# Order of VectorE's evictions, the engine of the masks, a matmul split and the place of local attention in a two-layer trunk

**Profiler page.** One profiled execution on the slowest core, in us unless ns is written; L12 is line 12 of the kernel. 1 busy time (PEld: TensorE's weight loads), 2 busy tenths in 40 slices (PEclk: granted clock), 3 DMA queues, 4 the chain that ended last, 5 costly groups with the idle time before them and its releaser, 6 DMA issues.

```text
span 2110.5 us, 42089 instructions; the slowest of 8 cores (2100.7 to 2110.5 us)
## 1 busy us (share of the span) xinstructions
PE 1927.1 (91%) x12516; PEld 932.7 (44%) x12744; DVE 1147.5 (54%) x2122; ACT 841.2 (40%) x1276; POOL 664.1 (31%) x641
## 2 busy tenths in 40 slices
PE   2778889988899999999998998998889999999997
PEld 1334444444444444444443345444444444444443
DVE  2567665666555344443566876576665543443343
ACT  2655455656454111111335654565655411111110
POOL 1565201010124444444455430010002433333334
PEclk9899999999999999999999999999999999999999
DMA  9846621010144434253541044101012421213112
GB/s 182 198 86 104 103 51 41 2 41 2 41 87 94 75 62 80 46 90 57 125 134 47 21 80 82 41 2 41 2 41 57 95 41 24 57 21 61 21 70 90
DMA packets 36944, 136.94 MB, mean 65 GB/s; under 512 B 4864, under 2 KB 4992, under 8 KB 29568
## 3 DMA queue, kind: packets, MB, share of 16 engines
q0 software_dynamic: 21936, 85.11, 24.4%
q1 hardware_dynamic: 14800, 49.13, 6.7%
HBM read 202.00 MB, written 17.32 MB: 104 GB/s over the span
## 4 chain that ended last, share of the span: by engine, by line
PE 79%; issue 6%; DVE 6%; ACT 3%; DMA 3%; POOL 2%; DVEq 0%; POOLq 0%; ACTq 0%; SPq 0%; another core or an unknown queue 0%
PE PS L1025 21%; PE PS L1017 20%; PE PS L990 10%; PE PS L897 5%; PE PS L1007 5%; PE PS L998 4%; PE PS L963 4%; PE PS L940 3%; DMA SB<-w_ada 2%; PE PS L917 2%; PE PS L884 1%; PE PS L903 1%; ACT SB L1112 1%; DVE PS L1326 1%; PE PS L973 1%
## 5 line engine op out<-in xcount | busy, mean ns | idle before, releaser
L1483 POOL TENSOR_TENSOR SB<-SB 128x512 f32<-128x512 f32 x320 | 407.1, 1273 | 1081.4 <-DVE SB L1401 1077.5
L1025 PE MATMUL PS<-SB 128*128 128x512 bf16 x2005 | 478.1, 379 | 4.3 <-DVE SB L1407 1.8
L1017 PE MATMUL PS<-SB 128*128 128x512 bf16 x2000 | 476.4, 379 | 2.8
L1125 ACT ACTIVATE SB<-PS 128x512 f32<-128x512 f32 x256 | 152.5, 597 | 673.9 <-PE PS L1017 671.9
L1112 ACT ACTIVATE SB<-PS 128x1024 bf16<-128x1024 f32 (+3 forms) x382 | 329.2, 914 | 174.1 <-PE PS L940 116.1
L1407 DVE SCALAR_TENSOR_TENSOR SB<-PS,SB 128x512 bf16<-128x512 f32 x256 | 176.8, 691 | 407.0 <-ACT SB L1125 407.0
L1401 DVE TENSOR_TENSOR SB<-PS,SB 128x512 f32<-128x512 f32 x320 | 220.6, 690 | 160.7 <-PE PS L1025 108.8
L1025 PEld LDWEIGHTS PS<-SB 128*128 128x128 bf16 x2048 | 199.9, 98 | 244.4 <-issue 4.7
L1017 PEld LDWEIGHTS PS<-SB 128*128 128x128 bf16 x2048 | 196.2, 98 | 229.2 <-issue 0.2
L990 PE MATMUL PS<-SB 128*128 128x512 bf16 x990 | 237.7, 380 | 7.1 <-DVE SB L1366 2.3
L897 PE MATMUL PS<-SB 128*128 128x512 bf16 x796 | 213.5, 390 | 6.1 <-ACT SB L1079 2.9
(11 more groups left out here) (113 smaller groups left out, 1629.6 us busy)
## 6 DMA issues: line engine op xcount, KB each, us to landing
SB<-x SPq DMA_DIRECT2D x32, 512.0 KB, 7.1
SB<-w_up POOLq DMA_DIRECT2D x16, 1024.0 KB, 9.4
SB<-w_down POOLq DMA_DIRECT2D x16, 1024.0 KB, 9.1
SB<-w_ada POOLq DMA_DIRECT2D x24, 512.0 KB, 7.8
SB<-w_ada POOLq DMA_DIRECT2D x48, 256.0 KB, 4.0
SB<-w_kvq POOLq DMA_DIRECT2D x8, 1024.0 KB, 11.2
SB<-w_gate POOLq DMA_DIRECT2D x8, 1024.0 KB, 9.7
xsp<-SB SPq DMA_DIRECT2D x16, 512.0 KB, 2.9
```

Of the source, the lines that this page charges most:

```text
L1017: ins = e.matmul(ps(it.t.b, 512), w[:, k, fc:fc + 128], h[:, k], start=k == 0, stop=k == 7)
L1025: ins = e.matmul(ps(it.t.b, 512), u[:, f, it.tq * 128:(it.tq + 1) * 128], w[:, f], start=f == 0, stop=f == 7)
L1483: e.tensor_tensor(out=xh, in0=xh, in1=yt(it.n), op=ALU.add).then_inc(sem['xadd'], 1)
```

**Starting point.**

| | us |
|---|---|
| time, median of 3 (2111.20 to 2113.89) | 2113.83 |
| the profiled execution: own time / span | 2112.04 / 2110.5 |
| TensorE busy | 1927.1 (91%) |
| VectorE busy | 1147.5 (54%) |
| ScalarE busy | 841.2 (40%) |
| GpSimd busy | 664.1 (31%) |
| TensorE busy in 200 to 600, the attention of layer 0 and what leads to it | 359.7 of 400 |
| TensorE busy in 700 to 1000, the MLP of layer 0 | 298.2 of 300 |

**Task.**

```python
h = adaln(rms_norm(x, g_mix), sh1, sc1)
q_a, k_a, v_a, q_b, k_b, v_b, gate_a, gate_b = split(h @ w_in)
# q, k of both kinds: RMS norm per head, then rotary
y_a = swa_attention(q_a, k_a, v_a, sinks) @ w_o_swa      # window 128, a sink per head
y_b = moba_attention(q_b, k_b, v_b) @ w_o_moba           # blocks of 256, own + best 3 past ones
mixed = sigmoid(gate_a) * y_a + sigmoid(gate_b) * y_b
x = x + gt1 * (mixed @ w_out)
h = adaln(rms_norm(x, g_mlp), sh2, sc2)
x = x + gt2 * (square(relu(h @ w_up)) @ w_down)
```

**Change tried.**

- Masks of `mb` groups move from VectorE to GpSimd, with a semaphore of their own; masks of `sw` groups stay.
- Where an oproj or cout item stands just ahead of the PV of an `mb` group of stretch 2 or 3, VectorE does that eviction after the group's block accumulation.
- Each of the four `sw` groups of a stretch stands in front of one head pair.
- The eight matmuls of a projection are parted 5:3 instead of 4:4 around the norm matmul of the projection before.
- The norms of the next layer start one step later in the MLP.
- The last residual addition moves from GpSimd to VectorE, and the last two half rows of the last tile are stored each by itself.

```diff
         def groups(s):
-            out = []
+            out, win = [], []
             for tq in range(4):
...
-                out.append(dict(kind='sw', ...
+                win.append(dict(kind='sw', ...
             for p in range(4):
+                out.append(win[p])
                 nch = 4 * s + 4
...
-                st['m'] = nxt('mask') + 1 if (g['kind'] == 'sw' or st['diag']) else None
+                st['m'] = nxt('mask_' + g['kind']) + 1 if (g['kind'] == 'sw' or st['diag']) else None
...
             if g.get('blk') is not None:
+                held = P[-2] if P[-2].k in ('oproj', 'cout') and P[-2] is not state.get('held') else None
                 add('att_blk', l=l, s=s, p=last['p'], blk=g['blk'], n=nxt('blk'), pv=last['n'] + 1,
                     mul=nxt('blm') if 0 < g['blk'] <= 2 * s else None)
+                if held is not None:
+                    held.late = True
+                    state['held'] = held
+                    add('held', of=held)
...
+            if (l, g, s) == (L - 1, 3, 3) and i >= 6:
+                add('store_half', s=s, tq=3, hf=i % 2, xadd=n + 1)
-            if g == 3 and i % 2 == 1:
+            elif g == 3 and i % 2 == 1:
...
-            if l + 1 < L and pi in (101, 109, 117):
-                queue.append(norm_steps(l + 1, 1, (pi - 101) // 8, all8))
+            if l + 1 < L and pi in (102, 110, 118):
+                queue.append(norm_steps(l + 1, 1, (pi - 102) // 8, all8))
...
                     # TensorE, qk1
-                    for k in range(4 * it.half, 4 * it.half + 4):
+                    for k in ((0, 1, 2, 3, 4), (5, 6, 7))[it.half]:
...
                     # TensorE, att_pv
-                            e.wait_ge(sem['pmask'], s_['m'])
+                            e.wait_ge(sem['pmask' if it.kind == 'sw' else 'pmskb'], s_['m'])
...
         # VectorE
             for it in plan:
+                if it.late:
+                    continue
+                if it.k == 'held':
+                    it = it.of
...
                 # down, after the product with the gate
+                    if it.n == totals['y'] - 1:
+                        xh = xt(it.s, it.tq)[:, 512:1024]
+                        e.wait_ge(sem['ytmp'], it.n + 1)
+                        e.wait_ge(sem['xadd'], it.n)
+                        e.tensor_tensor(out=xh, in0=xh, in1=yt(it.n), op=ALU.add).then_inc(sem['xadd'], 1)
...
         # GpSimd
+                elif it.k == 'att_mask' and it.kind == 'mb':
+                    for s_ in it.steps:
+                        if s_['m'] is None:
+                            continue
+                        e.wait_ge(sem['pexp'], s_['n'] + 1)
+                        p_, q0 = Pb(s_['n']), s_['q0']
+                        e.tensor_tensor(out=p_[:, :, q0:q0 + 128], in0=p_[:, :, q0:q0 + 128], in1=_bc(mL, 1, 2),
+                                        op=ALU.mult).then_inc(sem['pmskb'], 1)
...
                 elif it.k in ('cout', 'down'):
+                    if it.k == 'down' and it.n == totals['y'] - 1:
+                        continue
```

More of the change, by code:

```diff
@@ L90 @@
     mul: object = None
+    late: object = None
+    of: object = None
 class Tile:
@@ L444, in groups @@
                 ch = [i - 1, i] if i > 0 else [i]
-                out.append(dict(kind='sw', steps=[dict(c=c, tq=tq, first=c == ch[0], start=c == ch[0], stop=c == ch[-1],
+                win.append(dict(kind='sw', steps=[dict(c=c, tq=tq, first=c == ch[0], start=c == ch[0], stop=c == ch[-1],
                                                        last=c == ch[-1], q0=0, diag=c == i) for c in ch]))
             for p in range(4):
+                out.append(win[p])
                 nch = 4 * s + 4
@@ L660 @@
         + ['ss', 'vt', 'rstd', 'xn', 'xnp', 'hd', 'hda', 'ad', 'adx', 'adaf', 'sqq', 'rsq', 'xnq', 'tq', 'zs', 'qkd',
-           'km', 'vd0', 'vd', 'pexp', 'pmask', 'pv', 'accr', 'accd', 'atd', 'gcp', 'gbs', 'gbd', 'blm', 'blkd', 'tanh', 'mst', 'mx',
+           'km', 'vd0', 'vd', 'pexp', 'pmask', 'pmskb', 'pv', 'accr', 'accd', 'atd', 'gcp', 'gbs', 'gbd', 'blm', 'blkd', 'tanh', 'mst', 'mx',
            'ytmp', 'xadd', 'sqd', 'ud', 'ini', 'inip', 'silu', 'esk', 'rop', 'sin', 'ones',
@@ L1296, in _ @@
                             sem['vd'], 1)
-                elif it.k == 'att_mask':
+                elif it.k == 'att_mask' and it.kind == 'sw':
                     for s_ in it.steps:
-                        if s_['m'] is None:
-                            continue
                         e.wait_ge(sem['pexp'], s_['n'] + 1)
[L1302 to L1310, removed]
+                        p8 = Pb(s_['n']).rearrange('p a (b t) -> p (a b) t', t=128)
+                        e.tensor_tensor(out=p8, in0=p8, in1=_bc(mL if s_['diag'] else mU, 1, 8),
+                                        op=ALU.mult).then_inc(sem['pmask'], 1)
                 elif it.k == 'att_blk':
@@ L1541, in _ @@
                     e.dma_start(out=out_d[t * 128:(t + 1) * 128], in_=xt(it.s, it.tq)).then_inc(sem['d_out'], 16)
+                elif it.k == 'store_half':
+                    e.wait_ge(sem['xadd'], it.xadd)
+                    t, c = it.s * 4 + it.tq, slice(it.hf * 512, it.hf * 512 + 512)
+                    e.dma_start(out=out_d[t * 128:(t + 1) * 128, c], in_=xt(it.s, it.tq)[:, c]).then_inc(sem['d_out'], 16)
                 elif it.k == 'end':
-                    e.wait_ge(sem['d_out'], 256)
+                    e.wait_ge(sem['d_out'], 272)
     return nc
```

**Estimate beforehand.** TensorE was taken to set the end, its idle time being what can be won: 8 + 10 - 3 + 4 + 1 + 1 = 21 us, taken as 17 off 2113.8, giving 2097 us, 2080 to 2113 in 8 of 10 cases.

**Outcome.** The kernel now needs 0.95% more time.

The kernel became slower: 2132.39 and 2133.37 us, a ratio of 1.0095 to the kernel before, 95% interval 1.0079 to 1.0112, about 20 us more. In its two other runs, 2283.01 and 2391.47 us, the cores of one die ran at a lower clock, and every ratio here leaves such runs out. The profiled execution took 2132.39 us, its longest span is 2130.8 us on core 6.

The account below looks back on a forecast made before the run.

Parts of the forecast that it names:

- Placement of the local groups: Attention: spreads VectorE's work but puts two 0.69 us masks beside the evictions ending a head pair; nothing net.
- A mask behind an output addition: Block attention on GpSimd: a mask standing behind an output addition costs about 3 us of the masks' 10 us.
- Late evictions: Block attention on VectorE: evictions queued behind the ring's work no longer lengthen it; half counted, 8 us won.
- the ring: Block attention: the 0.70 us block addition ends, then PV, idle 0.59 us, begins; an eviction queued ahead lengthens it.
- Masks on GpSimd: Block attention: masks leave VectorE's queue, estimated 0.63 us each; 10 us won, less about 3 us behind output additions.
- Split, norms, end: Projections: split 4 us; later norms of the next layer: perhaps 1 us; program end, last addition and halved store: 1 us.
- The named way to slower: Attention: held evictions delay mixed sums, next tanh, then exponentials; 48 at 0.6 us cost 29 us, giving 2126; slower 0.15.

**Why the prediction was wrong.**

The forecast was 2097 us, 17 us faster; the kernel took about 2133 us, ratio 1.0095 (1.0079 to 1.0112). The main cause: the block masks, moved to GpSimd, waited there behind output additions of 1.26 us, because the new placement of the local groups put the diagonal groups of the first head pair among the cout fillers. With those additions put behind the masks, and nothing else altered, the changed kernel took 0.9994 of the time before (0.9979 to 1.0009): 21 us came back.

- **Placement of the local groups: "nothing net". This step failed.** I asked what the moved groups would meet on VectorE, not which groups would take their old place. Eight cout tiles are spread over the first eight or nine groups of stretches 2 and 3. Formerly four of those were local groups and the diagonal groups came after the last cout; now one is local, and the head pair's last two groups, which carry the masks, fall in. With the placement undone alone the kernel took 0.9970 (0.9956 to 0.9984), 26 us less than with it.
- **A mask behind an output addition: 3 us. Mis-sized.** I named the wait and priced it small, because I set the two masks of a group against some 2.7 us between the exponential and PV. It is a chain: block product, block addition, held eviction, output addition, mask, PV. In the group of the longest wait no filler matmul stood between QK and PV, and the block addition ended 0.44 us after the exponentials, so there was hardly any slack to hide the output addition in. In layer 0 the three largest waits of this kind were 2.36, 2.07 and 4.25 us; waits for masks came to 25.6 us in all. Behind such gaps TensorE ran at 1.2 of its 2.4 GHz for some microseconds, though not behind each: around the 2.36 us the granted clock stayed at 1.00, behind the 2.07 us it was 0.57 in the mean of 4 us, and behind the 4.25 us 0.57 in the mean of 8 us. I had not counted this. Over both layers' attention on core 6 the clock's loss (one minus the granted clock, summed over time) grew from 13.7 to 23.9 us, more than half as much as the waits did (50.4 to 67.1 us).
- **Late evictions: 8 us won. Wrong in sign.** Alone on the kernel before they took 1.0091 of its time (1.0069 to 1.0112), 19 us more. The wait that they were to shorten, PV for the block addition, was 17.0 us on core 2 and became 16.6 us; in the changed kernel it was 13.0 us with them and without. My own remark that only the block's two operations preceded PV in the stretch shown was the better reading: the ring's length was those operations. Put behind them, an eviction that had run during PV met what follows: the masks on VectorE (waits from 12.9 to 19.6 us) and the mixed sums that cout needs at the end of attention (from 2.2 to 6.7 us).
- **Masks on GpSimd: 7 us net.** Alone they gave 8 us (0.9962, 0.9950 to 0.9975), the size forecast, but by another path, so the agreement is in part luck. On core 6 the waits for masks fell by 6.2 us and not by 10, 3.9 us of it came back as waits for the block addition, and most of the gain was the clock's loss in attention, which the forecast did not count: 9.6 us before and 2.3 us after, in the mean of the eight cores. The estimate of 0.63 us for a mask was near: the median is 0.668 us, against 0.283 us on VectorE. The Trainium skill, "GPSIMD Engine Reference", section 4.1, advises VectorE for elementwise work and puts GpSimd at about half its speed with two inputs. By the medians here it is 2.4 times slower, and the move alone still won, since these masks had waited in VectorE's queue.
- **Split, norms, end: 4, 1 and 1 us.** The waits for squares fell by 2.5 us and those of the rotary matmuls rose from 9.8 to 10.6 us; layer 1's projections went from 139.3 to 137.1 us on core 6. From the last eviction to the end 1.8 us were saved. These three were not run alone.
- **The named way to slower** was a delay of the mixed sums by held evictions, at 2126 us. The first half of it came: with the late evictions alone the tanhs waited 28.0 us for mixed sums on core 2, where it was 18.8 us. But QK and PV did not wait longer for exponentials (5.4 us, 5.7 us before); what TensorE paid for this delay was cout's wait, 3.3 us at the end of each layer's attention. It explains the late evictions' cost in part, not the collision on GpSimd.

The parts do not add: late evictions alone cost 19 us, yet with masks on GpSimd and the local groups first, and the split and the end as well, the kernel is 6 us faster than before. What a part costs depends on whose queue its work ends in. The placement may not have a fixed sign either: with all masks on VectorE, late evictions took 1.0091 with the local groups first, and 1.0014 (0.9992 to 1.0035) with them apart, the split, norms and end included. Attention on core 2 was 786.2 us in the one and 772.6 us in the other, so most of that is not the split's or the end's; no run isolates the placement there. Left open: GpSimd's masks with the split and the end but neither late evictions nor placement was not tried.

**What to carry to other kernels.**

When work moves to an idle engine, list what already stands in that engine's queue at the same points of the plan, and what each of those items waits for: GpSimd was 31% busy before the change, and its queue still made the last two links of a chain of five. When groups are reordered, look at what takes their old place. Before putting an eviction off, find in the timeline an instance where it really precedes the operation that is waited for, and price a gap in TensorE with the slow matmuls behind it, which here cost more than half as much again as the gaps did.

**What the runs showed of the hardware.**

Masks on GpSimd and local masks on VectorE lengthen each other when they overlap. In the timeline of the kernel after:

```profile
260.57 1.29 POOL L1437 TENSOR_TENSOR SB<-SB 128x256 bf16<-128x256 bf16 x2 [2.21 <-ACT SB L1122]
...
268.45 1.76 DVE L1315 TENSOR_TENSOR SB<-SB 128x1024 bf16<-128x1024 bf16 x2
268.59 2.15 POOL L1437 TENSOR_TENSOR SB<-SB 128x256 bf16<-128x256 bf16 x2 [6.72 <-ACT SB L1122]
...
486.61 1.29 DVE L1315 TENSOR_TENSOR SB<-SB 128x1024 bf16<-128x1024 bf16 x2
```

Two masks on GpSimd alone take 1.29 us, beside VectorE's pair 2.15 us; VectorE's pair grows from 1.29 to 1.76 us. The longest single ones are 1.166 and 1.159 us, against medians of 0.668 and 0.684 us. The Trainium skill, "SBUF — State Buffer", section "SBUF: two separate sides", says that a VectorE instruction with two SBUF inputs and a GpSimd instruction that reads SBUF share a port pair, which the first to start holds for its whole instruction while the other blocks. The trace agrees that they hold each other up, but not by a whole instruction: a mask grew by at most 0.50 us, some 70% of the other's length, and the four that met here took 2.29 us from the first start to the last end, where their four medians add up to 2.70 us. It is a small part of the loss: local masks hold PV for 3.7 us in all, 1.2 us before.
